# Another order of the beginning of a two-layer diffusion backbone: weight splits, affine steps, modulation groups and filler multiplies

### What is the reference?

```python
def rmsnorm(h, w):
    hf = h.astype(jnp.float32)
    hf = hf * lax.rsqrt(jnp.mean(hf * hf, axis=-1, keepdims=True) + NORM_EPS)
    return (hf * w.astype(jnp.float32)).astype(h.dtype)

def adaln_params(cond, w_mod, b_mod):
    m = jax.nn.silu(cond) @ w_mod + b_mod
    return m.reshape(cond.shape[0], 1, N_MOD, D_MODEL)

def modulated_norm(h, w, mod, i):
    return rmsnorm(h, w) * (1.0 + mod[:, :, 3 * i + 1]) + mod[:, :, 3 * i]

def swiglu(y, w_up, w_down):
    a, b = jnp.split(y @ w_up, 2, axis=-1)
    return (jax.nn.silu(a) * b) @ w_down
...
    for l in range(DEPTH):
        mod_x = adaln_params(c, w_mod[l], b_mod[l])
        mod_c = adaln_params(c_ctx[None], w_mod[l], b_mod[l])
        x = ffn_sublayer(x, mod_x, 0, norm_w[l, 0], ffn1_w_up[l], ffn1_w_down[l])
        ctx = ffn_sublayer(ctx, mod_c, 0, norm_w[l, 0], ffn1_w_up[l], ffn1_w_down[l])
```

### What was edited?

The transfers of the constants CK and of the first up block are put elsewhere in SyncE's queue (x ahead of CK, the first up block ahead of WM 2). TensorE transposes x as soon as it has landed and ctx behind it, instead of both together. ScalarE takes three of the four sums of squares and the root ahead of the H copies, and splits weight block 0 ahead of the first affine step. ScalarE writes the rounded Y straight from XN, and VectorE computes the unrounded one by itself (`y0_full`), where ScalarE had done both. The k steps of units 2 and 3 are put behind the multiplies of later groups, and all `columns` results go to bank 7. TensorE multiplies ones by ones (`keep_clock`) 28 times before the condition is transposed, 18 times behind it, and 16, 12, 10 and 12 times ahead of four of the `first_units`.

```diff
@@ -193,7 +193,7 @@
             s.rb_acc = p.acc(7)
             s.vec_acc = p.acc(6)
             s.rows = [[p.acc(4), p.acc(5)] for g in range(4)]
-            s.cols_acc = [[p.acc(7), p.acc(6)] for g in range(4)]
+            s.cols_acc = [[p.acc(7), p.acc(7)][::-1] for g in range(4)]
             after.halves = []
         elif s.kind in ("up", "k"):
             totals(s.u, 4)
@@ -422,10 +422,11 @@
                 return v[:, k0:k0 + nk, col:col + P]
 
 
-            sp.dma_start(CK[:], keep_in).then_inc(keep_landed, 16)
             for t, src in enumerate((x[0], ctx_in[0])):
                 sp.dma_start(XROWS[:, 2 * t:2 * t + 2, :], src.rearrange("(t p) d -> p t d", p=P)
                              ).then_inc(x_landed[t], 16)
+                if t == 0:
+                    sp.dma_start(CK[:], keep_in).then_inc(keep_landed, 16)
             for s in stages:
                 if s.kind == "ada":
                     up_s, wu = follows(s), UP[0][0]
@@ -439,9 +440,11 @@
 
                     def load_up(cc):
                         load(up_s.u + cc, block_of(wu, 0, KT, (cc // 2) * P + (cc % 2) * FF))
-                    for b in range(4):
-                        load_mod(b)
+                    load_mod(0)
+                    load_mod(1)
                     load_up(0)
+                    load_mod(2)
+                    load_mod(3)
                     load_up(1)
                     for b in range(4, 8):
                         load_mod(b)
@@ -548,10 +551,10 @@
                         if h == 1:
                             ins.then_inc(unit_done, 1)
 
-            def keep_clock(n):
+            def keep_clock(n, bank=6):
 
                 for _ in range(n):
-                    mm(B[6][:, 0:P], ONES[:], ONES[:], start=True, stop=True)
+                    mm(B[bank][:, 0:P], ONES[:], ONES[:], start=True, stop=True)
 
             def sumsq(acc, sq, add, cols):
 
@@ -563,10 +566,13 @@
                 mm(B[4][:, 0:n], ONES[:], CV[:, cols], start=False, stop=True).then_inc(ss_done, 1)
 
 
+            pe.wait_ge(small_set, 1)
+            keep_clock(28, 3)
             pe.wait_ge(keep_landed, 16)
             ident = CK[:, CK_ID:CK_ID + P]
             pe.wait_ge(c_landed, 32)
             nc.tensor.transpose(B[6][:, 0:2 * KT], CROWS[:], ident[0:2 * KT, 0:2 * KT]).then_inc(c_turned, 1)
+            keep_clock(18, 3)
             for s in stages:
                 T = s.T
                 if s.kind == "ada":
@@ -601,7 +607,7 @@
                                 bank_wait(pe, up_s.acc[cc])
                                 pe.wait_ge(lo_done, up_s.u + cc + 1)
                         for k in ks:
-                            pe.wait_ge(y0_hi, k + 1)
+                            pe.wait_ge(y0_hi, 2 * k + 2)
                             for cc in units:
                                 for w in (HI, LO):
                                     mm(B[cc][:], w[cc][:, k * P:(k + 1) * P], Y[:, k, 0, :],
@@ -613,15 +619,17 @@
                                 if k == KT - 1:
                                     ins.then_inc(unit_done, 1)
 
-                    pe.wait_ge(x_landed[0], 16)
-                    pe.wait_ge(x_landed[1], 16)
-
-                    for k in range(KT):
-                        bank_wait(pe, s.turn[k])
-                        for t in range(4):
-                            ins = nc.tensor.transpose(B[s.turn[k].bank][:, t * P:(t + 1) * P],
-                                                      XROWS[:, t, k * P:(k + 1) * P], ident)
-                        ins.then_inc(x_turned, 1)
+
+                    for half in range(2):
+                        pe.wait_ge(x_landed[half], 16)
+                        for k in range(KT):
+                            if half == 0:
+                                bank_wait(pe, s.turn[k])
+                            for t in range(2 * half, 2 * half + 2):
+                                ins = nc.tensor.transpose(B[s.turn[k].bank][:, t * P:(t + 1) * P],
+                                                          XROWS[:, t, k * P:(k + 1) * P], ident)
+                            if half == 1:
+                                ins.then_inc(x_turned, 1)
                     bank_wait(pe, s.vec_acc)
                     pe.wait_ge(vec_landed, 16 * 5)
                     for g in range(2):
@@ -638,29 +646,36 @@
                     modulation(2)
                     modulation(3)
                     columns(0, 0)
-                    first_units((0, 1), (0, 1))
+                    drain_wait(pe, s.vec_acc)
+                    keep_clock(16)
+                    first_units((0, 1), (0,))
+                    first_units((0, 1), (1,))
                     modulation(4)
                     modulation(5)
                     columns(1, 1)
                     modulation(6)
                     modulation(7)
                     columns(1, 0)
+                    keep_clock(12)
                     first_units((2, 3), (0, 1))
-                    first_units((0, 1, 2, 3), (2, 3))
                     modulation(8)
                     modulation(9)
+                    first_units((0, 1), (2, 3))
                     columns(2, 1)
                     modulation(10)
                     modulation(11)
+                    first_units((2, 3), (2, 3))
                     columns(2, 0)
-                    first_units((4,), range(4))
                     modulation(12)
                     modulation(13)
-                    first_units((5,), range(4))
+                    keep_clock(10)
+                    first_units((4,), range(4))
                     columns(3, 1)
                     modulation(14)
                     modulation(15)
+                    first_units((5,), range(4))
                     columns(3, 0)
+                    keep_clock(12)
                     first_units((6, 7), (0, 1))
                     first_units((6, 7), (2,))
                     first_units((6, 7), (3,))
@@ -931,8 +946,11 @@
             A(SC[:].rearrange("p c k -> p (c k)"), B[6][:, 0:2 * KT], ACT.Silu).then_inc(drained[6], 1)
             A(RT4[:, 1:2], EPST[:, 0:1], ACT.Sqrt)
             act.wait_ge(x_landed[0], 16)
-            for t in range(2):
-                A(SQOUT[t][:], XROWS[:, t, :], ACT.Square, accum_out=SS4[:, t:t + 1]).then_inc(x_summed, 1)
+            for t in range(3):
+                if t == 2:
+                    act.wait_ge(x_landed[1], 16)
+                    act.wait_ge(x_summed, 1)
+                A(SQOUT[t % 2][:], XROWS[:, t, :], ACT.Square, accum_out=SS4[:, t:t + 1]).then_inc(x_summed, 1)
 
             for s in stages:
                 T, cols = s.T, s.cols
@@ -949,29 +967,29 @@
                             act.wait_ge(mods0_done, k // 2 + 1)
                             drain_wait(act, s.cols_acc[k // 2][0])
                             act.wait_ge(xn_done, k + 1)
-                            if k >= 4:
-                                act.wait_ge(y0_lo, k - 3)
                             for h, cs in enumerate(HCOLS):
-                                A(TMP[:, k % 4, cs], XN[:, k, 1, cs], ACT.Identity, bias=MODS[:, 0, h, k:k + 1],
-                                  scale=AMUL[:, h, k:k + 1]).then_inc(full_done, 1)
-                            act.wait_ge(full_done, 2 * k + 2)
-                            A(Y[:, k, 0, :], TMP[:, k % 4, :], ACT.Copy).then_inc(y0_hi, 1)
-
-                    for k in (0, 2, 3, 6):
-                        act.wait_ge(x_turned, k + 1)
-                        A(H[:, k, :], B[s.turn[k].bank][:], ACT.Copy).then_inc(drained[s.turn[k].bank], 1)
-                    act.wait_ge(x_summed, 2)
-                    act.wait_ge(ctx_summed, 2)
+                                A(Y[:, k, 0, cs], XN[:, k, 1, cs], ACT.Identity, bias=MODS[:, 0, h, k:k + 1],
+                                  scale=AMUL[:, h, k:k + 1]).then_inc(y0_hi, 1)
+
+                    def h_copy(*ks):
+                        for k in ks:
+                            act.wait_ge(x_turned, k + 1)
+                            A(H[:, k, :], B[s.turn[k].bank][:], ACT.Copy).then_inc(drained[s.turn[k].bank], 1)
+
+                    act.wait_ge(x_summed, 3)
+                    act.wait_ge(ctx_summed, 1)
                     A(RT4[:], SS4[:], ACT.Sqrt, bias=EPST[:, 0:1], scale=1.0 / D).then_inc(x_rooted, 1)
+                    h_copy(0, 1, 3)
                     rows_out(0, 1)
+                    h_copy(6)
+                    split_upto(0)
                     rows_out(0, 0)
                     y0(0)
-                    split_upto(0)
                     split_upto(1)
                     y0(1)
                     rows_out(1, 1)
+                    rows_out(1, 0)
                     split_upto(2)
-                    rows_out(1, 0)
                     y0(2)
                     split_upto(3)
                     y0(3)
@@ -1304,9 +1322,19 @@
                                                     both(VT[:, VT_NORM + 2 * g:VT_NORM + 2 * g + 2]),
```

(53 more changed lines are left out.)

### Where does the old version spend its time?

How to read it: one execution, slowest core, us unless ns; L and a number is a source line. 1 busy time by engine, 2 the same in 40 slices (tenths; PEclk the granted TensorE clock), 3 DMA queues, 4 the chain that set the end, 5 groups by cost and what they waited for, 6 DMA issues and landing times.

```text
span 2209.1 us, 28596 instructions
## 1 busy us (share of the span) xinstructions
PE 2159.6 (98%) x11799; PEld 1876.4 (85%) x11799; DVE 1360.9 (62%) x1781; ACT 753.3 (34%) x1029; POOL 0.2 (0%) x4
## 2 busy tenths in 40 slices
PE   5999999999999999999999999999999999999998
PEld 4788888987888888788888888888889889999998
DVE  3577777636588873477777767633335566556554
ACT  3422222434422222242222233222224444445443
POOL 0000000000000000000000000000000000000000
PEclk8999999999999999999999999999999999999999
DMA  9455555331355553235555545433334336655654
GB/s 271 141 165 172 165 162 168 112 102 39 115 153 165 177 162 97 86 119 172 167 172 156 169 123 153 133 96 93 96 98 123 95 104 185 183 171 160 182 176 123
DMA packets 474201, 314.75 MB, mean 142 GB/s; under 512 B 9808, under 2 KB 452568, under 8 KB 473816
## 3 DMA queue, kind: packets, MB, share of 16 engines
q1 hardware_dynamic: 454864, 242.38, 37.7%
q10 hardware_dynamic: 19208, 70.54, 10.0%
HBM read 311.83 MB, written 1.05 MB: 142 GB/s over the span
## 4 chain that ended last, share of the span: by engine, by line
PE 92%; DVE 4%; ACT 3%; issue 1%; DMA 0%; DVEq 0%; SPq 0%; ACTq 0%
PE bank L491 28%; PE bank L493 28%; PE bank L492 28%; PE bank L707 1%; PE bank L742 1%; DVE LO L1146 1%; PE bank L607 1%; ACT HI L858 1%; PE bank L525 1%; ACT G L1046 1%; PE bank L529 0%; DVE G L1458 0%; PE bank L611 0%; DVE Y L1243 0%; DMA XROWS<-in_ctx_dram 0%
## 5 line engine op out<-in xcount | busy, mean ns | idle before, releaser
L1146 DVE TENSOR_TENSOR LO<-RAW,HI 128x1024 fp32r<-128x1024 f32 (+1 forms) x448 | 539.7, 1205 | 484.7 <-ACT HI L858 484.6
L491 PE MATMUL bank<-Y,HI 128*128 128x512 f32 (+1 forms) x2256 | 786.8, 349 | 0.0
L493 PE MATMUL bank<-Y,LO 128*128 128x512 f32 (+1 forms) x2256 | 784.4, 348 | 0.0
L492 PE MATMUL bank<-Y,HI 128*128 128x512 f32 (+1 forms) x2256 | 784.4, 348 | 0.0
L858 ACT ACTIVATE HI<-RAW 128x1024 fp32r<-128x1024 f32 (+1 forms) x448 | 464.8, 1039 | 589.3 <-PE bank L493 564.4
L491 PEld LDWEIGHTS bank<-Y,HI 128*128 128x128 f32 x2256 | 427.3, 189 | 53.8 <-issue 0.7
L492 PEld LDWEIGHTS bank<-Y,HI 128*128 128x128 f32 x2256 | 427.3, 189 | 53.5 <-issue 0.2
L493 PEld LDWEIGHTS bank<-Y,LO 128*128 128x128 f32 x2256 | 427.2, 189 | 53.5
L1158 DVE SCALAR_TENSOR_TENSOR MODACC<-MODRAW,SC,MODACC 128x1024 f32<-128x1024 f32 x224 | 277.2, 1279 | 0.4
L491 PE MATMUL bank<-Z,HI 128*128 128x512 f32 (+1 forms) x770 | 268.3, 348 | 0.0
L493 PE MATMUL bank<-Z,LO 128*128 128x512 f32 (+1 forms) x770 | 266.9, 347 | 0.0
(11 more groups left out here) (170 smaller groups left out, 1873.7 us busy)
## 6 DMA issues: line engine op xcount, KB each, us to landing
RAW<-in_ffn_w_up_dram SPq DMA_DIRECT2D x176, 512.0 KB, 3.9
MODRAW<-in_w_mod_dram ACTq DMA_DIRECT2D x128, 512.0 KB, 3.7
RAW<-in_w_in_dram SPq DMA_DIRECT2D x128, 512.0 KB, 4.1
RAW<-in_ffn_w_down_dram SPq DMA_DIRECT2D x64, 512.0 KB, 4.2
RAW<-in_ffn_w_down_dram SPq DMA_DIRECT2D x32, 384.0 KB, 3.9
WM<-in_w_mod_dram SPq DMA_DIRECT2D x16, 512.0 KB, 8.5
RAW<-in_w_ret_out_dram SPq DMA_DIRECT2D x16, 512.0 KB, 4.2
RAW<-in_w_conv_out_dram SPq DMA_DIRECT2D x16, 512.0 KB, 4.4
```

What stands on the lines that cost most here:

```text
L491: mm(bank, hi, X[:, k, 0, cols], start=first, stop=False)
L492: mm(bank, hi, X[:, k, 1, cols], start=False, stop=False)
L493: return mm(bank, lo, X[:, k, 0, cols], start=False, stop=end)
L1146: V_.tensor_tensor(LO[v % SLOTS][:, 0:n], RAW[v % SLOTS][:, 0:n], HI[v % SLOTS][:, 0:n].bitcast(F32), ALU.subtract).then_inc(lo_done, 1)
```

### How long did it take before?

| | |
|---|---|
| time, median of 3 runs | 2207.2 us (2206.72 to 2208.02) |
| the profiled execution | 2211.11 us, its span 2209.1 us |
| mean granted TensorE clock | 0.993 |
| PE busy | 2159.6 us (98%) |
| PEld, DVE, ACT busy | 1876.4, 1360.9, 753.3 us |
| PE busy in the first tenths of the span | 5999 (slices of 55 us) |
| granted clock in the first slice | 8 tenths, 9 in all later ones |

### What happened to the run time?

The edit hardly moved the run time (-0.29%).

The changed kernel took 2200.66 us (median of 10 runs, 2200.14 to 2202.62) where the kernel before took 2207.12 us: a ratio of 0.9971, 95% interval 0.9962 to 0.9981, faster by about 6.5 us. The profiled execution of it took 2200.42 us, its span is 2198.6 us, its mean granted clock 0.999. Two runs of the kernel before, beside the last experiments, took 2400.3 and 3736.8 us at a mean granted clock of 0.845 and 0.637; these two are left out of the medians here.

A forecast was written before the change was run, and what follows sets the result against it. The prediction took the kernel as bound by TensorE; start -5.5, stops -6.3, short waits -1.8 and clock -6.0 against fillers +7.8 sum to -11.8 us, giving 2195.4 us, range 2189 to 2202.

The forecast's parts named there:

- a sum of -11.8 us: Beginning of the kernel: savings at start, stops, short waits and clock, less filler multiplies, total -11.8 us.
- That TensorE carries the saving to the end: From the up stage on TensorE hardly ever stops, so what the beginning saves, the end gets.
- stops and short waits: Beginning: three affine-step stops of about 2.09 us go, -6.3; three column waits of about 0.6 get work, -1.8.
- the lower clock: Beginning: about 30 of 96 multiplies ran at the lower clock; at full clock 0.2 us less each, -6.0.
- the 34 multiplies of ones after the start: Fillers after the start: 34 multiplies at 0.23 us each, a cost of +7.8 us.
- The step that failed: the start: First up multiply at 22.5 us instead of 28.03, through earlier root and first split ahead of affine step: -5.5.
- 1.5 us later than 10.22: Start: the transposes, behind 46 filler multiplies, were to start about 1.5 us later than 10.22.
- ScalarE's split of the first weights: Start, kernel before: first up multiplies at 28.03 since ScalarE splits the first weights only at 23.64, behind the affine step.

The follow-up runs named there:

- the last experiments: The changed kernel once more, 2200.66 us, and the changed kernel with only the 28 and 18 start multiplies of ones, without the 50 later ones, 2201.52 us.

### Why was the prediction right in direction and 5 us too far down?

**The direction and the main cause.** The forecast was 2195.4 us, from a sum of -11.8 us; measured were 2200.7 us against 2207.1. The gain comes from the new order of the work: with the order alone, without any of the added multiplies of ones, the kernel took 2198.4 us against 2209.6 (ratio 0.9948, 0.9934 to 0.9961), while the multiplies of ones alone, in the old order, gave 0.9997 (0.9988 to 1.0006). In the trace of the order alone the first up multiply starts at 23.66 us instead of 28.03, the three waits for the affine step are 1.43, 0.43 and 1.74 us instead of 2.09 each, and the beginning ends at 67.48 us instead of 77.01. The start is earlier mainly since the first up multiply waits for the split of one weight block, done at 23.41 us, where the kernel before waited for two, done at 27.77 us. Which part of the new order is worth how much was read from the traces and not run part by part.

**That TensorE carries the saving to the end: right.** What the beginning saves in the trace, 8.8 us, is not given back later; the span became 10.5 us shorter, 1.7 of it where the kernel is unchanged.

**The stops, the clock and the later series, together: right.** The prediction took 8.1 us for stops and short waits and 6.0 us for the lower clock, less 7.8 us for the 34 multiplies of ones after the start: -6.3 from the first up multiply to the end of the beginning. In the traces this stretch went from 48.98 us (28.03 to 77.01) to 41.83 us (26.35 to 68.18): -7.15. The series of 12, 10 and 12 took 2.68, 2.25 and 2.68 us from their start to the next multiply, 7.6 in all, and no up multiply ran at the lower level any more (granted clock 1.00 from 26.35 to 68.18 us).

**The step that failed: the start.** The prediction let the first up multiply start at 22.5 us, a saving of 5.5; it starts at 26.35, a saving of 1.7. It put the transposes, behind the 46 first multiplies of ones, 1.5 us later than 10.22, which comes to about 0.23 us for each of the 46. They took from 1.04 to 13.43 with one small transpose in between, 0.27 each, and the transposes came 3.2 us later. It gave no sum that carries this delay down the chain of transposes, H copies, XN and affine step, and none for the 16 further multiplies of ones that stand right ahead of the first up multiply (22.78 to 26.35). With the order alone it starts at 23.66, near the forecast; with the order and the 46 at 25.31; with everything at 26.35. It also took ScalarE's split of the first weights, at 23.64 us, for what held the first up multiply before; that is part of it, but the last wait was for VectorE's rest of the second block.

**The multiplies of ones were taken for the price of a gain; they returned a little less than they cost.** The prediction had those after the start cost 7.8 us and return 6.0 through the clock, with an order that saves the rest. That balance was about right after the start. With all 96 the first up multiply came 2.7 us later than with the order alone, and the rest of the beginning took 2.0 us less. The 46 first ones buy almost nothing: with the order and these 46 alone, the clock in 20 to 30 us still read 0.74 and the beginning ended at 69.17 us, 1.7 us later than without them. In both, TensorE waits 2.46 us for the split weights right ahead of the first up multiply, and the clock is low behind that wait. The later ones, put on top of the 46, brought the end of the beginning from 69.17 to 68.18 us.

**The base of the sum.** The forecast took its savings from a trace of an execution of 2211.1 us and subtracted them from the median of that kernel, 4 us lower. Runs of the kernel before with a mean granted clock of 0.994 to 0.995 took 2206.8 to 2207.1 us, those at 0.992 to 0.993 took 2208.1 to 2211.6 us (one chip); the execution with the trace had 0.993. A difference of 0.001 in the mean clock over 2209 us is 4.4 us at half speed, so 2.2 us of work. So part of what the trace showed as lost, the median run had not lost; how much of it in the beginning can't be told, since only one execution of that kernel has a trace. The 5.3 us between forecast and measured saving are then, about, 3.8 too much from the start, 0.8 too little from the rest of the beginning, 1.7 saved behind it that no one forecast, and 4.0 from the base.

### What carries over to other kernels?

Let a saving on the critical path be made by order first: move the split or step that the next multiply needs ahead of what it doesn't need, and put ready multiplies into each wait. Add multiplies that only hold the clock last, one series at a time, and compare each with the idle time that it fills; the series ahead of the last two groups took 2.25 and 2.68 us here, where the waits without them were 0.43 and 1.74 us. A series that stands ahead of work that others wait for delays them: the 46 at the start put the transposes 6.9 us later (13.43 against 6.52 without them). And when a sum rests on the clock of one execution, look at the clocks of the other runs first.

### What did the runs show of the hardware?

At the start of the program TensorE runs at the lower level, though the view of the granted clock reads 1.00 there. The first window of the changed kernel, and the line of its multiplies of ones up to 15 us (duration min, median, max in ns):

```profile
0.00:10.00 10.00, 8.96 (x63) 8.81 (x64) 1.30 (x6) 2.06 (x4) 0.20 (x4) 1.00 0.72 252
...
L557 PE MATMUL bank<-ONES x92: 274/275/580, 1.0 to 13.3; 128*128 128x128 f32 x92
```

The slowest took 580 ns, the median 275. The transposes, ahead of which TensorE had one small multiply to do in the kernel before, took 5.79 us there and 3.66 us behind the multiplies of ones, so these return 2.1 us on the transposes, of the 12.4 us until the transposes start. The Trainium skill, in "TensorE: Matmul & The Clock Gate", Part 1, says that the throttled state is the default and that activity releases it; these durations agree.

Whether the clock falls in the same stop differs between the traces, though the program there is the same. Where the next stage waits for its norm, near 890 us, the changed kernel shows the first two lines below, the new order alone the second two:

```profile
892.21 0.80 PE L494 MATMUL bank<-M,HI 128*128 128x512 f32 x1 [2.96 <-DVE M L1292]
...
890.00:895.00 5.00, 2.79 (x7) 2.22 (x8) 2.69 (x4) 1.57 (x2) 0.00 (x0) 0.70 0.01 3
```

```profile
891.56 0.50 PE L494 MATMUL bank<-M,HI 128*128 128x512 f32 x1 [2.97 <-DVE M L1285]
...
890.00:895.00 5.00, 3.44 (x15) 2.88 (x16) 2.12 (x4) 1.58 (x2) 0.00 (x0) 1.00 0.14 42
```

TensorE stood idle for 2.96 and 2.97 us; in the first the clock was at the lower level behind it, in the second it stayed full. The changed kernel's first ten times come in two groups, 2200.1 to 2200.8 us (clock 0.998 to 0.999) and 2202.2 to 2202.6 us (0.997 to 0.998), about one such fall apart: 0.30 of these 5 us and 0.04 of the next 5, where its clock read 0.96, are 1.7 us, an estimate. (Of seven later ones, six lie in or close by these groups and one at 2205.2 us.) The same section of the Trainium skill says that the moment at which the clock comes up at the beginning of a kernel varies from run to run, as the gate doesn't start anew with the kernel. That the falls differ for the same reason, and that the two groups come from such falls, is an inference, since both traces of the changed kernel are of the first group.
